# A hybrid DeltaNet and gMLP layer on eight cores: the own 128 positions leave the second half's FFN, k and v, and go through them later with positions stationary

### Which function is being tuned?

```python
h = x                                                   # 1024 positions x 1024
h = h + 0.5 * swiglu_ffn(rmsnorm(h), w_gate, w_up, w_down)      # 1024 -> 2816 -> 1024
n = rmsnorm(h); proj = n @ w_in                         # q k v, gate g, beta, decay, u, v, gate A, gate B
q, k, v = silu(causal_conv4(qkv)); q, k = l2norm(q), l2norm(k)
o = gated_delta_rule_chunked(q, k, v, beta, log_alpha)  # a state of 8 heads x 128 x 128, along the positions
y_a = (rmsnorm(o) * silu(g)) @ w_o
y_b = (gelu(u) * (W_s layernorm(gelu(v)) + b)) @ gmlp_w_o       # within 128 positions
h = h + (sigmoid(gate_a) * y_a + sigmoid(gate_b) * y_b) @ w_out
h = h + 0.5 * swiglu_ffn(rmsnorm(h), ...);  return rmsnorm(h)
```

### What does the change do?

The second half's FFN, k, v, beta and decay run over 384 positions in place of 512. The own 128 positions get their own passes in the list `early`, with positions stationary and 512 weight columns moving: gate and up (`gu1`, 11 blocks of 4 slots), a transpose of the hidden values (`hf`), down (`dn1`, 2 blocks of 11 slots) onto x loaded with positions on partitions, the norm as a matmul with a diagonal (`hn`), k and v (`ko`, `vo`, 2 blocks of 4 slots each), their transposes (`kT`, `vT`), a convolution of their own and their l2 norms (`ks`). `early` and the query fill three chunks, the projections fill the last. Weight slots: 82 more.

```diff
-CHUNK_WEIGHTS = (1.3, 1, 1, 0.8)
+CHUNK_WEIGHTS = (1.1, 1, 1)
...
-    mid = []
+    early, late = [], []
+
+    def block(out, kind, b, slots=DT // KPS):
+        x = plan.unit(kind, 0, b, 0, [KPS] * slots)
+        out += [(x, s) for s in range(slots)]
 
     def blocks(out, kind, n, slots=DT // KPS):
         for b in range(n):
-            x = plan.unit(kind, 0, b, 0, [KPS] * slots)
-            out += [(x, s) for s in range(slots)]
-
-    def bare(out, kind):
-        out += [(plan.unit(kind, 0, b), None) for b in range(NB)]
-    mid += [(plan.unit("v", 1, hd, 0, [DT]), 0) for hd in range(HEADS - LATE, HEADS)]
-    bare(mid, "hT")
-    mid += [(plan.unit("q", 1, hd, 0, [DT]), 0) for hd in range(HEADS)]
-    blocks(mid, "gv", NB)
-    bare(mid, "qs")
-    blocks(mid, "gu", NB)
-    blocks(mid, "go", NB)
-    bare(mid, "mix")
-    blocks(mid, "ga", NB)
-    bare(mid, "sgT")
-    blocks(mid, "gb", NB)
-    blocks(mid, "yb", NB)
+            block(out, kind, b, slots)
+
+    def bare(out, kind, p=0, b=0):
+        out.append((plan.unit(kind, p, b), None))
+
+    def pair(out, kind):
+        for b in range(NB):
+            bare(out, kind, 0, b)
+
+    def query(out, hd):
+        out.append((plan.unit("q", 1, hd, 0, [DT]), 0))
+    early += [(plan.unit("v", 1, hd, 0, [DT]), 0) for hd in range(HEADS - LATE, HEADS)]
+    for b in range(GU):
+        block(early, "gu1", b)
+        if b:
+            bare(early, "hf", 0, b - 1)
+    bare(early, "hf", 0, GU - 1)
+    blocks(early, "dn1", NB, FT // KPS)
+    pair(early, "hn")
+    blocks(early, "ko", NB)
+    early.append((plan.unit("ab", 2, 0, 0, [DT]), 0))
+    query(early, 0)
+    bare(early, "kT", 0, 0)
+    query(early, 1)
+    query(early, 2)
+    bare(early, "kT", 0, 1)
+    query(early, 3)
+    bare(early, "abT", 2)
+    query(early, 4)
+    bare(early, "cum", 2)
+    query(early, 5)
+    pair(early, "ks")
+    for hd in range(HG + 2, HEADS):
+        query(early, hd)
+    block(early, "vo", 0)
+    pair(early, "qs")
+    block(early, "vo", 1)
+    pair(early, "vT")
+    blocks(late, "gv", NB)
+    blocks(late, "gu", NB)
+    blocks(late, "go", NB)
+    pair(late, "mix")
+    blocks(late, "ga", NB)
+    pair(late, "sgT")
+    blocks(late, "gb", NB)
+    blocks(late, "yb", NB)
...
-    fill.update(spread_over(mid[:-KEPT], range(NCH, 2 * NCH), SLOW, CHUNK_WEIGHTS))
+    fill.update(spread_over(early, range(NCH, 2 * NCH - 1), SLOW, CHUNK_WEIGHTS))
+    fill.update(spread_over(mid[:-KEPT], range(2 * NCH - 1, 2 * NCH), SLOW, (1,)))
...
+        WIDTH = (HALF, HALF - OWN, OWN)
+        SPAN = (slice(0, HALF), slice(0, HALF - OWN), slice(HALF - OWN, HALF))
+        CH = (slice(0, NCH), slice(0, NCH - 1), slice(NCH - 1, NCH))
...
         def by_pool(n):
 
-            return plan.kts[n][0].kind in ("k", "ab", "v", "q", "yb") + PROJ
+            u, s = plan.kts[n]
+            if u.kind in ("gu1", "dn1"):
+                return s % 2 == 1
+            return u.kind in ("k", "ab", "v", "q", "yb") or (u.kind in PROJ + ("ko", "vo") and s % 4 != 1)
...
-                    A(hh[:, u.i - sum(FF_GROUPS[:u.g]), :], up_s[:, :], ACT.Copy).then_inc(ff["hi"], 1)
+                    A(hh[:, u.i - sum(FF_GROUPS[:u.g]), SPAN[u.p]], up_s[:, SPAN[u.p]], ACT.Copy).then_inc(ff["hi"], 1)
...
+                elif u.kind == "gu1":
+                    act.wait_ge(acc_done, u.u + 1)
+                    if u.i >= 2:
+                        act.wait_ge(fo["hid"], u.i - 1)
+                    A(sgo[u.i % 2][:, :], a[:, 0:BLK // 2], ACT.Silu, scale=col[2][:, NCH - 1:NCH]).then_inc(fo["silu"], 1)
+                elif u.kind == "hf":
+                    act.wait_ge(acc_done, u.u + 1)
+                    A(hho[:, 2 * u.i:2 * u.i + 2, :], a[:, 0:BLK // 2].rearrange("p (k i) -> p k i", k=2), ACT.Copy)\
+                        .then_inc(fo["hh"], 1)
...
+                if u.kind == "gu1":
+                    dve.wait_ge(acc_done, u.u + 1)
+                    dve.wait_ge(fo["silu"], u.i + 1)
+                    if u.i >= 2:
+                        dve.wait_ge(acc_done, U["hf", 0, u.i - 2, 0].u + 1)
+                    STT(hido[u.i % 2][:, :], a[:, BLK // 2:BLK], col[2][:, NCH - 1:NCH], sgo[u.i % 2][:, :], mult, mult)\
+                        .then_inc(fo["hid"], 1)
+                if u.kind == "hf":
+                    dve.wait_ge(fo["hh"], u.i + 1)
+                    t = slice(2 * u.i, 2 * u.i + 2)
+                    TT(hlo[:, t, :], a[:, 0:BLK // 2].rearrange("p (k i) -> p k i", k=2), hho[:, t, :].bitcast(f32), sub)\
+                        .then_inc(fo["hl"], 1)
+                if u.kind == "dn1":
+                    dve.wait_ge(acc_done, u.u + 1)
+                    dve.wait_ge(xo_in, 16)
+                    STT(ht[:, o], a[:, :], 0.5, ht[:, o], mult, add).then_inc(fo["h"], 1)
+                    dve.wait_ge(rows_sq, u.i + 1)
+                    if u.i == 0:
+                        nc.vector.tensor_reduce(bnst[:, 12:13], up_s[:, :], AX.X, add).then_inc(rows_stat, 1)
+                        dve.wait_ge(rows_stat, 1)
+                        TS(bnst[:, 13:14], bnst[:, 12:13], 1.0 / D, consts[:, 0:1], mult, add).then_inc(rows_stat, 1)
+                    else:
+                        nc.vector.tensor_reduce(bnst[:, 14:15], total[:, :], AX.X, add).then_inc(rows_stat, 1)
+                        dve.wait_ge(rows_root, 1)
+                        nc.vector.reciprocal(bnst[:, 14:15], bnst[:, 14:15]).then_inc(rows_stat, 1)
+                        dve.wait_ge(rows_stat, 4)
+                        TS(diag[:, :], ident[:, :], bnst[:, 14:15], None, mult).then_inc(rows_stat, 1)
+                if u.kind == "hn":
+                    dve.wait_ge(fo["xh"], HG * (u.i + 1))
+                    for j in range(HG):
+                        m = HG * u.i + j
+                        STT(xl[:, m, SPAN[2]], a_h[:, j, :], vecs[:, V_NM + m:V_NM + m + 1], xh[:, m, SPAN[2]].bitcast(f32),
+                            mult, sub).then_inc(fo["xl"], 1)
...
+            def conv_owned(u):
...
+                for hd in range(HG):
+                    t, w = tap(hd, TAPS - 1)
+                    last = TS(a4[:, hd, :], t, w, None, mult)
+                last.then_inc(co["step"], 1)
+                for j in range(TAPS - 2, -1, -1):
+                    dve.wait_ge(co["step"], (TAPS - 1) * i + TAPS - 1 - j)
+                    for hd in range(HG):
+                        t, w = tap(hd, j)
+                        last = STT(a4[:, hd, :] if j else wide[:, HG * u.i + hd, SPAN[2]], t, w, a4[:, hd, :], mult, add)
+                    last.then_inc(co["step"] if j else co["done"], 1)
...
+                if s == "G" and c == LAST:
+                    pe.wait_ge(l2["used"], L2_K + NB)
+                if s == "u5" and c == LAST:
+                    pe.wait_ge(co["silu"], 2 * NB)
...
-                part = slice(HALF // 2 if u.kind == "q" else 0, HALF)
+                part = slice(HALF // 2, HALF) if u.kind == "q" else SPAN[u.p]
...
+                elif u.kind in ("gu1", "ko", "vo"):
+                    positions(u, s, lambda k: xh[:, k, own_at], lambda k: xl[:, k, own_at],
+                              ready=(lambda k: [(fo["xl"], k + 1)]) if u is U["ko", 0, 0, 0] else None)
+                elif u.kind == "dn1":
+                    positions(u, s, lambda k: hho[:, k, :], lambda k: hlo[:, k, :],
+                              ready=(lambda k: [(fo["hl"], k // 2 + 1)]) if u.i == 0 else None)
+                elif u.kind == "ab":
+                    features(u, xh, xl)
...
+                        elif u.kind == "hn":
+                            last = MM(a4[:, j, :], ht[:, o], diag[:, :], start=True, stop=True)
+                        elif u.kind in ("kT", "vT"):
+                            last = nc.tensor.transpose(a4[:, j, :], kvraw[u.kind == "vT"][:, o], ident[:, :])
```

More of the change, by code:

```diff
@@ L123, in make_plan @@
+    blocks(late, "gu", NB)
[5 more added lines that the diff above has]
+    blocks(late, "yb", NB)
     tail = []
-    for kind, n, s in (("ya", NB, DT // KPS), ("wo", NB, DT // KPS), ("gu2", GU2, DT // KPS), ("dn2", NB, FT // KPS)):
+    for kind, n, s in (("ya", NB, DT // KPS), ("wo", NB, DT // KPS), ("gu2", GU, DT // KPS), ("dn2", NB, FT // KPS)):
         blocks(tail, kind, n, s)
-    return plan, ffn, kv, mid, tail
+    return plan, ffn, kv, early, late, tail
@@ L229, in build @@
         dn_w = new("dn_w", [P, P])
-        halo = new("halo", [P, 2 * HEADS, 4])
+        halo = [new(f"halo{p}", [P, 2 * HEADS, 4]) for p in range(HALVES)]
         col = [new(f"col{n}", [P, 8]) for n in range(6)]
@@ L242, in build @@
             o_ += int(np.prod(t.shape[1:])) * 4
-        ab_z, ab_y, ab_t = (over(n, (k, 0), [P, HALF]) for n, k in (("ab_z", "X"), ("ab_y", "D"), ("ab_t", "AT")))
+        abw = [over(n, (k, 0), [P, HALF]) for n, k in (("ab_z", "X"), ("ab_y", "D"), ("ab_t", "AT"))]
         conv_late = tile("conv_late", [P, HALF + 8], f32, GATE_AT)
@@ L248, in build @@
         own = [P, D]
```

(133 more changed lines are left out.)

332 lines of the change are left out of this document (205 added, 127 removed).

### Where does the old version spend its time?

How to read it: one execution, slowest core, us unless ns; L and a number is a source line. 1 busy time by engine, 2 the same in 40 slices (tenths; PEclk the granted TensorE clock), 3 DMA queues, 4 the chain that set the end, 5 groups by cost and what they waited for, 6 DMA issues and landing times.

```text
span 1505.7 us, 25771 instructions; the slowest of 8 cores (1483.9 to 1505.7 us)
## 1 busy us (share of the span) xinstructions
PE 1392.0 (92%) x10938; PEld 1131.9 (75%) x10938; DVE 797.1 (53%) x1269; ACT 654.3 (43%) x982; POOL 240.2 (16%) x134
## 2 busy tenths in 40 slices
PE   4999999999999899999999999999779879978997
PEld 3888888888787777877887887777678657756765
DVE  4443444345676754444453455568635173437886
ACT  5232232233476424224423323456334756555775
POOL 1000000000572000000000000233224455640000
PEclk9999999999999999999999999999878768988998
DMA  4333333333422222222222221223123344547896
GB/s 138 114 97 96 98 98 98 98 91 84 155 84 70 84 85 59 83 75 81 71 85 72 71 75 55 76 76 93 57 86 88 112 139 134 162 145 248 286 325 211
DMA packets 47345, 167.76 MB, mean 111 GB/s; under 512 B 5280, under 2 KB 5424, under 8 KB 47232
## 3 DMA queue, kind: packets, MB, share of 16 engines
q1 hardware_dynamic: 45648, 161.04, 35.1%
q0 software_dynamic: 1296, 4.56, 1.0%
q10 hardware_dynamic: 288, 0.52, 0.1%
HBM read 165.58 MB, written 0.52 MB: 110 GB/s over the span
## 4 chain that ended last, share of the span: by engine, by line
PE 78%; DVE 8%; ACT 6%; DMA 5%; issue 2%; POOL 0%; POOLq 0%; SPq 0%; DVEq 0%; ACTq 0%
PE acc L1234 21%; PE acc L1235 20%; PE acc L1236 20%; DMA w_raw<-in_w_gu 2%; DVE w_lo L798 2%; ACT w_hi L515 2%; PE acc L1254 2%; PE acc L1255 2%; PE acc L1256 2%; PE aux L1391 2%; PE aux L1381 1%; PE aux L1433 1%; DMA w_raw<-in_w_dn 1%; DVE dn_TTc L992 1%; PE aux L1341 1%
## 5 line engine op out<-in xcount | busy, mean ns | idle before, releaser
L515 ACT ACTIVATE w_hi<-w_raw 128x1024 fp32r<-128x1024 f32 (+2 forms) x308 | 320.8, 1046 | 668.9 <-PE acc L1236 569.7
L1234 PE MATMUL acc<-xh,w_hi 128*128 128x512 f32 (+2 forms) x1040 | 417.6, 402 | 26.0 <-DVE w_lo L798 13.2
L1235 PE MATMUL acc<-xl,w_hi 128*128 128x512 f32 (+2 forms) x1040 | 405.6, 390 | 0.0
L1236 PE MATMUL acc<-xh,w_lo 128*128 128x512 f32 (+2 forms) x1040 | 405.5, 390 | 0.0
L488 POOL TENSOR_TENSOR w_lo<-w_raw,w_hi 128x1024 fp32r<-128x1024 f32 (+1 forms) x90 | 211.9, 2364 | 1100.7 <-ACT w_hi L515 1100.4
L798 DVE TENSOR_TENSOR w_lo<-w_raw,w_hi 128x1024 fp32r<-128x1024 f32 (+1 forms) x218 | 260.8, 1203 | 78.5 <-ACT w_hi L515 77.5
L1234 PEld LDWEIGHTS acc<-xh,w_hi 128*128 128x128 f32 (+1 forms) x1040 | 200.6, 193 | 72.6 <-issue 19.2
L1236 PEld LDWEIGHTS acc<-xh,w_lo 128*128 128x128 f32 (+1 forms) x1040 | 200.6, 193 | 40.9
L1235 PEld LDWEIGHTS acc<-xl,w_hi 128*128 128x128 f32 (+1 forms) x1040 | 201.0, 193 | 39.9 <-issue 2.8
L1234 PE MATMUL acc<-hh,w_hi 128*128 128x512 f32 x352 | 140.7, 400 | 0.0
L1235 PE MATMUL acc<-hl,w_hi 128*128 128x512 f32 x352 | 138.0, 392 | 0.0
(11 more groups left out here) (287 smaller groups left out, 1701.6 us busy)
## 6 DMA issues: line engine op xcount, KB each, us to landing
w_raw<-in_w_gate SPq DMA_DIRECT2D x44, 512.0 KB, 3.5
w_raw<-in_w_up SPq DMA_DIRECT2D x44, 512.0 KB, 3.5
w_raw<-in_w_gu SPq DMA_DIRECT2D x44, 512.0 KB, 5.6
w_raw<-in_w_mix SPq DMA_DIRECT2D x40, 512.0 KB, 4.0
w_raw<-in_w_down SPq DMA_DIRECT2D x32, 512.0 KB, 3.5
w_raw<-in_w_dn SPq DMA_DIRECT2D x22, 512.0 KB, 5.6
w_raw<-in_w_k SPq DMA_DIRECT2D x16, 512.0 KB, 3.6
w_raw<-in_w_v SPq DMA_DIRECT2D x16, 512.0 KB, 3.6
```

Source lines behind the costliest of these rows:

```text
L515: A(his[b][:, 0:w], raws[r][:, 0:w], ACT.Copy).then_inc(w_hi_done, 1)
L1234: MM(o, hi[:, k, :], a[:, k, part], start=(k == 0), stop=False)
L1235: MM(o, hi[:, k, :], z_[:, k, part], start=False, stop=False)
L1236: last = MM(o, lo[:, k, :], a[:, k, part], start=False, stop=(k == kt - 1))
```

### How long did it take before?

| | |
|---|---|
| time, median of 3 runs (lowest, highest) | 1509.06 us (1505.3, 1510.09) |
| profiled execution: time, span of its slowest core | 1507.91 us, 1505.7 us |
| spans of the eight cores | 1483.9 to 1505.7 us |
| busy: TensorE, VectorE, ScalarE, GpSimd | 1392.0, 797.1, 654.3, 240.2 us |
| a 512-column matmul, its weight load | 389 ns, 188 ns |
| between two starts of 512-column matmuls, at 1010 to 1018 us | 0.227 us |
| ScalarE, high part of a slot | 1046 ns mean |
| VectorE, low part of a slot | 1203 ns mean |
| moved by DMA | 167.76 MB |
| first half's chunks; k and v of the second half | 501 to 969 us; 969 to 1062 us |
| second half's chunks | 1062, 1135, 1207, 1278 to about 1345 us |

### What was expected?

TensorE was taken to bound the kernel up to 1062 us, but not in the second half's chunks. 1509 - 107 saved + 5 given back + 77 added in the last four chunks = 1484 us, range 1462 to 1507.

### Did it help?

Change in run time: +6.5%.

The changed kernel takes 1603.78 us (median of 4 runs, 1598.86 to 1610.94), 1.0649 times the kernel before (95% interval 1.0622 to 1.0677): slower by 6.5%, where a gain of 1.7% was forecast.

What follows compares the result with a forecast made beforehand.

Steps and rivals of the forecast that it cites:

- the change saves 107 us less 5 up to the second half's chunks: Before 1062 us: 1896 FFN, k and v matmuls each save 0.057 us, 107 us; some 5 given back.
- the tail stays as it is: Behind the last four chunks: the forecast's sum holds no term for a change of the tail.
- the four chunks hold 335 us of matmuls at the full clock: Second half's four chunks: 240 us for three and 95 for the last, 335 us if TensorE never waits.
- waits and clock add only 25 us to them: Last four chunks: waits and a lower clock put at 25 us, making 360 us, 77 more than before.
- The turn of a raw buffer: Second half's chunks: landing 4.0, then 1.05 and GpSimd's 2.36 us, over three raw buffers, about 2.5 us a slot.
- 94 slots in 240 us: Second half's first three chunks: at about 2.5 us a slot, 94 slots go into their 240 us.
- the last chunk takes 95 us without waits: Second half's last chunk: 60 us of projections beside some 35, 95 us if TensorE never waits.
- The strongest way to the other side: Last four chunks: clock near 0.74, slots at 2.9 us, 400 us or more, kernel 1524 us; slower: 0.09.

### Why was the prediction wrong?

The forecast was 1484 us, in 1462 to 1507, a gain; it came to 1603.78, a loss of 6.5%. The main cause of the slowdown is the supply of weight slots in the second half's four chunks. A slot of 512 KB feeds TensorE for 24 matmuls when positions move (512 columns each, with 512 positions), and for six when they are stationary; the change sends 82 more slots through the same three raw buffers, in the chunks. With loads a quarter as large and low parts 64 columns wide there, all else kept (the supply nearly free, as it is called below), the ratio to the kernel before falls from 1.065 to 1.010: 5.5 of 6.5 points. The kernel before was not run with the same relief; it had 0.7 us of waits for low parts in these chunks.

- That the change saves 107 us less 5 up to the second half's chunks: right within 6 us. Matmuls of 384 columns start 0.17 us apart, three quarters of the 0.227 of 512, and the chunks begin 96 us earlier, at 965.8 in place of 1062.2 us.
- That the tail stays as it is: right within 3 us.
- That the four chunks hold 335 us of matmuls at the full clock: about right. With the supply nearly free they took 382 us, 339 of them with TensorE busy, at a clock of 0.93; in the changed kernel TensorE was busy for 358 us, at 0.90.
- That waits and clock add only 25 us to them: this step failed. They added 129: the chunks took 464 us up to the delta rule's output, where 360 was forecast for them and some 10 us behind it, and they grew by 190 us, not by 77. TensorE waited 57.7 us for GpSimd's low parts in the positions-stationary product and 12.4 for VectorE's, where it had waited 0.7 before. The turn of a raw buffer (load, high part, GpSimd's low part) was reckoned as 4.0 + 1.05 + 2.36 = 7.4 us, with three buffers 2.5 a slot, and that was right for a dense stretch: eight loads in a row were issued 2.5 us apart. It was then set against 94 slots in 240 us, 2.55 each, as if a mean at the ring's limit cost next to nothing. But TensorE takes slots in bursts, one every 1.4 us, and the ring stops when ScalarE is busy with the chunk's stages or a low part stands behind another one (turns of 7.9 and 9.1 us in the last chunk); with a mean at its limit it has nothing left to catch up with. Over the own gate and up, and over the projections, a slot came every 3.3 us; with the supply nearly free every 2.6. How much of this the bursts make, and how much the longer turns, no run separates. The Trainium skill has GpSimd 1.96 times slower than VectorE at a two-input elementwise operation on 2048 fp32 elements (GPSIMD Engine Reference, section 3.1); this case comes near it, with 2405 against 1271 ns for a slot's low part of 1024 columns, 1.89 times.
- That the last chunk takes 95 us without waits: it took 147, the largest excess of the four. Its 44 slots of projections used to be spread over four chunks, and now must wait for the own positions' FFN. At 95 us they would need a slot every 2.2 us, which even the 2.5 us of the prediction's own sum denies. That comparison was made for the other three chunks and not for this one.
- The strongest way to the other side named the supply, with slots at 2.9 us, over 400 us for the four chunks and 1524 us in all; a slower kernel got a chance of 0.09. Slots did come late, at 3.3 us. But it also had the clock stay near 0.74, and that was wrong: the four chunks ran at 0.88 to 0.93, more than before, and its 1524 us were still 80 short.

No single station of the supply is the cause. GpSimd's low parts alone narrowed: 1.036. Loads alone quartered: 1.0475. A fourth raw buffer: 1583.7 us, about 1.054; ScalarE's waits for loads fell from 131 to 29 us, but those for a free split buffer grew from 6.7 to 69.5.

What is left is small and partly open. With the supply nearly free, the own convolution cut from 16 operations to 7 for each four heads took the ratio from 1.010 to 1.0035, and the longest wait for a low part from 9.7 to 3.8 us. The norm between FFN and k makes TensorE wait 6.3 us once, read from the trace and not tried. With the convolution whole and ScalarE's high parts narrowed too the ratio was 1.0025, but with an interval from 0.9983 to 1.0066: they seem to cost something, and how much stays open.

In none of these runs does the change win. It adds as many matmul columns as it takes away, so all it could win were TensorE's waits and low clock in the second half's chunks: 273 us with 230 of busy TensorE, at 0.79 of the full clock. With the supply nearly free that clock was 0.87 to 0.98 in the four chunks, and 28 us of waits other than for low parts remained, of 43 before.

### What carries over to other kernels?

Before work is moved from a form in which weights are stationary to one in which they stream, count weight slots beside matmul columns: with the same columns, a slot fed TensorE for a quarter of the time. Then set the slots of each stage, one by one, against the ring's whole turn (load, each conversion with what queues ahead of it, use), divided by its buffers; a stage that needs the ring's full rate in the mean may not get it: here the ring gave a slot in 2.5 us at a dense stretch, the chunks asked for one every 2.6, and they got one every 3.3. And filling can win no more than the waits and the lost clock that it fills.

### What did the runs show of the hardware?

- In the last chunk a load of 512 KB of the projections landed in 4.6 us (the core moving 168 GB/s) and one of 128 KB in 2.1 (50 GB/s), so a quarter of the bytes took almost half the time. A straight line through the two leaves 1.3 us for no bytes at all, an estimate that takes the different traffic as equal. The Trainium skill's fit for a DMA has about 2.0 us of fixed cost (DMA: Bandwidth & Descriptors, "Anatomy of one DMA", for the GpSimd path); these loads, on SyncE's queue, agree that a part is fixed, and their estimate of it is smaller.
- The granted clock went with how well TensorE was fed: 0.76 in the stretch of 27 us in which it waited 12.56 us at one go, 0.93 in the 30 us behind it. Right behind the wait, from 1309.4 to 1313.3 us, 512-column matmuls started 0.43 us apart, the lower level of 1.2 GHz; from 1317.6 on they started 0.23 apart, that of 2.4 GHz. The two stretches:

```profile
1283.00:1310.00 27.00, 12.43 (x61) 10.25 (x62) 13.01 (x40) 10.58 (x18) 8.97 (x5) 0.76 0.26 78
1310.00:1340.00 30.00, 27.19 (x199) 21.60 (x197) 17.84 (x28) 14.51 (x16) 17.77 (x8) 0.93 0.62 193
```
